# Streaming encoder layer: zero rows by DMA, the convolution from batch 8, one swish block every second batch

### What does this kernel compute?

```python
h = _rmsnorm(x, norm1_g) * (1 + scale) + shift
z = h @ w_in                                   # -> u_a, u_g, q, k, v, f
u = u_a * sigmoid(u_g)                         # gated input of the convolution
q, k = _rmsnorm(q), _rmsnorm(k)                # per head
logf = log_sigmoid(f + b_f)
# causal depthwise convolution of width 31, then layer norm over channels, then swish
y = conv(u_hist, conv_w) + conv_b
conv_out = silu((y - mean(y)) * rsqrt(var(y) + EPS) * ln_g + ln_b)
# attention with a cumulative log-forget bias
s = q @ k.T * HEAD_DIM**-0.5 + (cum_q - cum_k), masked to the past
attn = softmax(s) @ v
x = x + g1 * (concat(conv_out, attn) @ w_out)
h = _rmsnorm(x, norm2_g) * (1 + sc2) + sh2
x = x + g2 * ((silu(h @ w_gate) * (h @ w_up)) @ w_down)
```

### What was edited?

Three things. The zeros of rows 64 to 127 of `qT` and `kT` come by DMA from a new input of zeros, issued by SyncE (two transfers of 512 KB per chunk), instead of two VectorE memsets per chunk; for chunk 0 they go ahead of the load of x tile 6, for the others behind the stores of the chunk before. The tables of the convolution move by two batches (the sample chunk's by three). Its layer norm's swish takes one block every second batch, from one batch later on.

```diff
+    zeros=(64, 8, 256), w_out=(128, 8, 1024), w_gu=(11, 128, 2, 8, 256), w_down=(128, NF, 1024),
...
-    C0 = [6, 38, 70, 102, 139]
+    C0 = [8, 40, 72, 104, 142]
...
-    LN_C = {conv_end(j, 3) + 6 + c: (j, c) for j in range(5) for c in range(4)}
+    LN_C = {conv_end(j, 3) + 7 + 2 * c: (j, c) for j in range(5) for c in range(4)}
...
-    LAST = NB + 4
+    LAST = NB + 5
...
 def sync_program(e):
...
-        for t in range(5, 7):
-            load_x(t)
+        load_x(5)
+
+        def zero_rows(j):
+
+            for heads in (qT32, kT32):
+                e.dma_start(out=heads[64:128, :, 256 * j:256 * j + 256], in_=I["zeros"]).then_inc(
+                    *sig(f"qk_pad{j}", by=16))
+
+        for hh in range(2):
+            e.wait_ge(*at("w_qk_cast", hh))
+        e.wait_ge(*at("w_v_cast"))
+        zero_rows(0)
+        load_x(6)
...
                 if t is not None and t <= 16:
                     load_x(t)
+            if j < 3:
+                zero_rows(j + 1)
...
 def scalar_program(e): / def vector_program(e):    (heads_q, heads_k)
             if i < 16 and i % 4 == 0:
-                e.wait_ge(*at("qk_pad", i // 4))
+                e.wait_ge(*at(f"qk_pad{i // 4}"))
...
 def vector_program(e):
-        def zero_rows(j):
-
-            for heads in (qT32, kT32):
-                e.memset(heads[64:128, :, 256 * j:256 * j + 256], 0.0).then_inc(*sig("qk_pad", j))
...
-                    for hh in range(2):
-                        e.wait_ge(*at("w_qk_cast", hh))
-                    e.wait_ge(*at("w_v_cast"))
-                    zero_rows(0)
-                elif 0 < j < 4 and s == 2:
-                    zero_rows(j)
```

More of the change, by code:

```diff
@@ L30 @@
     w_u=(4, 128, 8, 256), w_qk=(2, 128, 4, 1024), w_v=(128, 8, 512),
-    w_out=(128, 8, 1024), w_gu=(11, 128, 2, 8, 256), w_down=(128, NF, 1024),
+    zeros=(64, 8, 256), w_out=(128, 8, 1024), w_gu=(11, 128, 2, 8, 256), w_down=(128, NF, 1024),
     small_a=(128, 336), small_b=(128, 1648), small_c=(128, 416),
@@ L1607 @@
         w_qk=f(wi[:, :, 1024:2048].reshape(128, 2, 4, 1024).transpose(1, 0, 2, 3)), w_v=f(wi[:, :, 2048:2560]),
-        w_out=f(by_row(w_out[0])), w_gu=f(gu.transpose(3, 0, 1, 2, 4)), w_down=f(by_row(w_down[0])),
+        zeros=np.zeros((64, 8, 256), np.float32), w_out=f(by_row(w_out[0])), w_gu=f(gu.transpose(3, 0, 1, 2, 4)), w_down=f(by_row(w_down[0])),
         small_b=_packed(1648, [(SMALL_B[k], sb_[k]) for k in SMALL_B]),
```

### Where does the old version spend its time?

The page is one execution under the profiler, slowest core; times in us unless marked ns, Lnnn a source line. Parts: engine busy times, 40 slices in busy tenths (PEclk is TensorE's granted clock), DMA queues, the critical chain, the costliest instruction groups (busy, mean ns, idle before and its releaser), DMA issues.

```text
span 1184.0 us, 20882 instructions; the slowest of 8 cores (1179.3 to 1184.0 us)
## 1 busy us (share of the span) xinstructions
PE 995.8 (84%) x7400; PEld 501.9 (42%) x7400; DVE 426.4 (36%) x800; ACT 442.4 (37%) x779; POOL 186.9 (16%) x271
## 2 busy tenths in 40 slices
PE   0467868797488797877689888999999999999998
PEld 0223334344244343433345564444444444444453
DVE  2565555564233424344425653122112112111111
ACT  2235656555255667575824563111111111100000
POOL 2225344424422222221100000000000000000000
PEclk9979889898699697979779998999999999999999
DMA  9873121101947564642398120196222110333311
GB/s 283 294 232 107 54 90 54 45 36 74 113 87 147 113 138 99 124 79 29 50 220 309 72 81 1 37 166 114 45 44 42 37 36 1 99 123 125 125 59 58
DMA packets 55253, 119.77 MB, mean 101 GB/s; under 512 B 20976, under 2 KB 29680, under 8 KB 51056
## 3 DMA queue, kind: packets, MB, share of 16 engines
q1 hardware_dynamic: 47376, 77.95, 21.1%
q0 software_dynamic: 7200, 36.29, 17.7%
q10 hardware_dynamic: 576, 4.19, 1.1%
HBM read 118.78 MB, written 26.33 MB: 123 GB/s over the span
## 4 chain that ended last, share of the span: by engine, by line
PE 61%; ACT 14%; DVE 10%; issue 8%; DMA 4%; POOL 2%; SPq 1%; ACTq 1%; DVEq 0%; POOLq 0%
PE ps L1167 60%; DVE arena L808 2%; ACT arena L623 2%; ACT arena L719 2%; DVE arena L956 2%; ACT arena L659 1%; ACT arena L752 1%; DMA arena<-xt 1%; DMA arena<-w_qk 1%; DVE arena L847 1%; ACT arena L755 1%; DMA arena<-w_ada 1%; SPq L382 1%; ACT arena L605 1%; ACT arena L668 1%
## 5 line engine op out<-in xcount | busy, mean ns | idle before, releaser
L1167 PE MATMUL ps<-arena 128*128 128x512 bf16 (+10 forms) x7064 | 974.1, 310 | 169.3 <-ACT arena L719 39.6
L1167 PEld LDWEIGHTS ps<-arena 128*128 128x128 bf16 (+3 forms) x7064 | 479.2, 105 | 654.8 <-issue 304.7
L719 ACT ACTIVATE arena<-ps 128x1024 bf16<-128x1024 f32 (+1 forms) x160 | 140.2, 893 | 98.1 <-PE ps L1167 96.8
L1140 DVE TENSOR_TENSOR arena<-ps,arena 128x512 bf16<-128x512 f32 (+1 forms) x110 | 63.7, 596 | 242.8 <-PE ps L1167 242.6
L780 ACT ACTIVATE arena<-ps 128x512 f32<-128x512 f32 (+1 forms) x110 | 57.4, 522 | 249.8 <-PE ps L1167 249.0
L1159 DVE SCALAR_TENSOR_TENSOR arena<-ps,arena 128x512 f32<-128x512 f32 x32 | 23.9, 751 | 127.7 <-PE ps L1167 117.2
L623 ACT ACTIVATE arena<-arena 128x128 bf16<-128x128 f32 x112 | 46.1, 482 | 60.6 <-DVE arena L808 60.6
L574 POOL DMA_DIRECT2D arena<-w_gu x11 | 5.8, 531 | 377.5 <-PE ps L1167 377.5
L808 DVE TENSOR_TENSOR arena<-arena 128x1024 f32<-128x1024 f32 (+1 forms) x34 | 43.2, 1270 | 43.9 <-ACT arena L616 43.9
L465 POOL TENSOR_TENSOR arena<-arena 128x512 f32<-128x512 f32 (+1 forms) x34 | 35.5, 1043 | 97.6 <-ACT arena L671 97.6
L815 DVE TENSOR_SCALAR arena<-arena 128x128 bf16<-128x128 f32 x112 | 35.0, 375 | 3.8 <-DVE arena L808 0.9
(11 more groups left out here) (113 smaller groups left out, 505.9 us busy)
## 6 DMA issues: line engine op xcount, KB each, us to landing
arena<-xt SPq DMA_DIRECT2D x32, 512.0 KB, 13.8
arena<-w_gu POOLq DMA_DIRECT2D x11, 1024.0 KB, 8.5
arena<-arena SPq DMA_DIRECT2D x256, 33.8 KB, 3.5
arena<-w_ada POOLq DMA_DIRECT2D x16, 512.0 KB, 6.8
x_scratch<-arena SPq DMA_DIRECT2D x16, 512.0 KB, 4.6
arena<-x_scratch SPq DMA_DIRECT2D x16, 512.0 KB, 7.6
yp<-arena SPq DMA_DIRECT2D x32, 256.0 KB, 2.0
arena<-w_ada ACTq DMA_DIRECT2D x4, 1024.0 KB, 15.5
```

The costliest lines, as they stand in the source:

```text
L719: e.activation(out=PT[n % 3][:, 0:w], in_=bank(pair(n), 1024)[:, 0:w], func=AF.Exp).then_inc(*sig("pt", n))
L1140: e.tensor_tensor(out=hid[:, f, t0:t0 + n], in0=bank(bank_of("up", f, ci))[:, 0:n], in1=sil[k % 2][:, 0:n], op=ALU.mult).then_inc(*sig("hi ...
L1167: return e.matmul(out=out, lhsT=lhsT, rhs=rhs, start=start, stop=stop, skip_group_check=True)
```

### How fast was the old version?

| | |
|---|---|
| time, median of 3 runs (lowest to highest) | 1184.93 us (1184.5 to 1184.96) |
| the profiled execution's own time | 1185.52 us |
| its span, slowest of 8 cores | 1184.0 us |
| TensorE busy | 995.8 us (84%) |
| VectorE busy | 426.4 us (36%) |
| ScalarE busy | 442.4 us (37%) |
| GpSimd busy | 186.9 us (16%) |
| chain that ended last | TensorE 61%, ScalarE 14%, VectorE 10%, issue 8%, DMA 4% |

### Did it help?

Faster: a run takes 1.2% less time than it did.

The changed kernel takes 1170.97 us in the median against 1184.95 us before: ratio 0.9876, 95% interval 0.9857 to 0.9894, faster by 1.2% or about 14.7 us. The profiled execution took 1166.8 us, span 1165.3 us on core 6; it is the fastest of the changed kernel's runs (the other two took 1169.19 and 1172.76 us), so sums from the traces come out some us larger than the ratio.

What follows compares the result with a forecast made beforehand. The prediction saw three bounds: VectorE's fills in the projection's chain of waits, ScalarE's swish in attention, and TensorE's wait for the first convolution operand. Terms: 13 + 12 + 2 - 6 = 21 us gained, 1164 us, range 1154 to 1177.

Steps and rivals of the forecast that it cites:

- The forecast for this step: Projection stage: removing VectorE's two fills per chunk, 3.9 us a chunk in the chain of waits, gives about 13 us.
- The step on the swish: Attention: swish spread over eight batches instead of four returns half of TensorE's excess idle in four stretches, 12 us.
- The step on the convolution: Attention, first convolution operand: two more batches before it fill about 2 us of TensorE's 10.07 us wait.
- The junction: Behind attention: loads of x wait for the later last swish block, costing 6 us of new TensorE wait.
- The strongest case for a slower kernel: Junction: output weights and x share full queues with feed-forward weights, costing 15 us; 1190 us; chance of slower 0.08.

### Why was the prediction right in direction and too large?

The kernel became faster by 1.2%, about 14.7 us (1184.95 to 1170.97 us); 21 us were forecast, 1164 us, and the time lies in the stated range.

**The main cause of the measured gain is that VectorE's fills are gone.** The kernel with the zeros by DMA alone, with every table as before, took 1170.71 us, ratio 0.9891 (0.9875 to 0.9908): 12.9 of the 14.7 us, and by the intervals the two can't be told apart. Attention began 13.0 us earlier. The forecast for this step was 13 us, from two fills of 1.76 us a chunk in the chain of waits, and it holds. Its size in each chunk was less even than forecast: the first copy of q's heads moved by 1.7 us in the mean of the cores, chunks 1 to 3 gave 3.6 us each in the mean. On the slowest core of the changed kernel one sees what may have taken part of chunk 0's share. Its timeline (SPq is SyncE's queue):

```profile
81.60 1.35 SPq L330 DMA_DIRECT2D arena<-zeros  x2
...
83.66 5.58 SPq L349 DMA_DIRECT2D arena<-sconv  x4
...
92.09 0.38 SPq L345 DMA_DIRECT2D vp<-arena  x1
...
97.31 0.59 ACT L721 COPY arena<-ps 128x512 f32<-128x512 f32 x1 [1.89 <-DMA vp<-arena]
97.80 1.01 ACT L664 COPY arena<-ps 70x1024 bf16<-70x1024 bf16 x1
```

The zeros of chunk 0, the x tile and the small loads behind them now stand right ahead of the first v store, and ScalarE's next copy of v waits 1.89 us for that store (0 to 2.29 us on the eight cores, 1.35 in the mean; before, it did not wait). The forecast had the zeros travel while the queues are lightly used; in chunk 0 they stand in a queue with a store behind them. That chunk 0 has lost part of its share to this is read from the trace and was not tried.

**The step on the swish named the right place and missed a mechanism.** I took the excess idle of TensorE in four swish stretches, 6.2 us each, and let half come back: 12 us. With the blocks of all chunks put back into adjacent batches, one batch earlier, the attention stage took 296.9 us instead of 278.6: the new batches of the swish are worth 18.3 us, with a scatter of about 2 us between executions. The part I had not counted is the clock. In the swish stretch before, TensorE was busy 6.71 of 14 us and the granted clock 0.56; over the whole stage it was 0.82 before and 0.91 after, and the same 2,864 matmuls took 225.9 us before and 217.5 us after, in the mean of the cores whose traces hold them all: 8.4 us, a little under half of the stage's gain. TensorE's clock has the levels 1.2 and 2.4 GHz, and a higher mean is less of the stage at the lower one. (The Trainium skill, page "TensorE: Matmul & The Clock Gate", section "HAM oscillation — how this bites in real kernels", tells of a matmul kernel in which waits between matmuls put TensorE back to the lower clock; the traces here agree, 0.56 in a swish stretch, where TensorE is idle for half of the time, against 0.91 in the stretch behind it.) With the earlier start and the spacing kept, the stage took 286.2 us: 10.7 of the 18.3 us go to the spacing and 7.6 to starting one batch later, in this order; the later start without the spacing was not run.

**The step on the convolution was wrong in sign.** I gave two more batches ahead of the first shifted copies 2 us of gain. The changed kernel with the convolution from batch 6 again took 1164.72 us, ratio 0.9836 against 0.9876 with intervals that just fail to meet (0.9819 to 0.9854, 0.9857 to 0.9894), and its attention stage 3.0 us less, which alone would be little beyond the scatter of 2 us. The wait for the copies is shorter with the later start, 4.86 us in the changed kernel against 7.87 with batch 6 (one core each), so the forecast mechanism is there; but a shorter wait at one place is not an earlier end of the stage, and where the stage loses it again is open.

**The junction was mis-sized: 6 us forecast, 11.7 measured** (114.8 to 126.5 us from the end of attention to the feed-forward part), and the reason given was only half of it. The forecast was that the loads of x start late, because they wait for the last swish block, which now comes behind the last attention batch. They do, 1.1 us behind the end of attention instead of 5.7 ahead. But moving that block back ahead of the end gave the junction only 2.1 us, while holding the feed-forward weights back until the first eight tiles of x had landed took it to 116.6 us and the kernel to 1159.88 us, with x issued as late as in the changed kernel. The first residual sum then began 9.5 us after the issue of x instead of 20.8. So about 10 of the 11.7 us come from the feed-forward weights, which nobody needs for another 100 us, and which travel beside x on another queue (GpSimd's, x is on SyncE's) while the DMA engines are busy all the time (mean busy share 0.97 to 1.00 on the slowest core). Most of it is TensorE standing still until VectorE has x, 8.4 us in the mean of the cores. The pause costs more than its length: behind it matmuls begin 0.43 us apart for about 5 us, twice their later distance, which is the lower level of the clock, and the 144 matmuls around the pause take 32.0 us in the mean where they took 30.2 before. The rest is mainly a new wait for the output weights, 2.5 to 3.8 us on four of the eight cores, which stays with the feed-forward weights held back. The strongest case for a slower kernel had named this collision, at 15 us and as something unlikely. (The Trainium skill, page "DMA: Bandwidth & Descriptors", section "Queues, rings and completion order", says that a DMA engine takes turns between the queues that have work for it; 9.5 us without those weights against 20.8 us beside them agrees.)

**The sum.** 12.7 + 18.2 - 11.7 = 19.2 us by the traces, 21 forecast: the projection's 13 us was right for its reason, but for the rest two errors, too little for the swish and too little for the junction, nearly cancel, and that the total of the traces came so near is luck. Against the kernel with the zeros by DMA alone, the new batch numbers gave 16 us in attention and lost 12 at the junction, and in the times nothing clear is left of them: ratio 0.9891 with the zeros alone and 0.9876 with all, 1.8 us where 8 were forecast for them (12 + 2 - 6). That is the miss in the total. The traces show more than the ratio because the profiled execution was the changed kernel's fastest; why its times scatter (1166.8 to 1172.76 us) when those before do not (1184.5 to 1185.64 us) is open.

### What carries over to other kernels?

When a schedule makes one stage shorter, look at what the next stage loads: a prefetch (a load ahead of its use) without urgency that starts at the old end of the stage may now be issued ahead of the load that is needed first. Put the urgent load first by a wait, even if the bytes are the same. And where an engine holds up TensorE in bursts, spreading the bursts can pay twice, once in idle time and once in the granted clock, so look at the time of the same matmuls at a high and at a low granted clock, and not only at the gaps.

### What did the runs show of the hardware?

- On the cores whose traces hold all 2,864 matmuls of the attention stage, TensorE was busy 224.7 to 229.2 us before and 214.9 to 219.9 us after, for the same matmuls. In the three kernels with adjacent swish blocks the stage's granted clock was 0.82 to 0.85 on every core, in the changed kernel and in the one with the convolution from batch 6 it was 0.88 to 0.93.
- The pause at the junction cost TensorE more than its length: behind the 7.51 us wait for x, on the slowest core, the first dozen matmuls began 0.43 us apart, twice their later distance, and the 144 matmuls around the pause took 33.5 us, against 30.1 on the slowest core before.
- With eight tiles of x issued behind two loads of feed-forward weights (each tile 512 KB; the first residual sum needs the first four), that sum started 20.8 us after the issue of x, and 9.5 us without those weights. A head start of 5.7 us before the end of attention, with those weights 1.0 us before it, had been enough before (12.1 us from issue to the first sum); a head start of 0.9 us over them was not (21.6 us).
- The two fills begin 2.14 us apart (142.42 and 144.56 us) though each row shows 1.76 us, so what the profile lists as 0.38 us of issue between them belongs to the price of a fill. The mean gain of 3.6 us a chunk is close to two such prices, 4.28 us.
